# Context halves of the gate tiles in one pass of 512 columns, joined by VectorE at the end of its step

### Which function is being tuned?

```python
h = _rmsnorm(x, norm1_g) * (1 + scale1) + shift1
u = h @ w_in
q, k, v, p_in, c_in, g_in = _split_in(u)
...
gates = jax.nn.sigmoid(g_in + b_gate).reshape(B, L, N_BRANCH, D)
merged = gates[:, :, 0] * y_a + gates[:, :, 1] * y_b + gates[:, :, 2] * y_c
```

### What does the change do?

In the stretch beside the attention the context tile of a unit is no longer summed of three products of 256 columns per piece. The high weights multiply the high and the low half of the context in one matmul of 512 columns, into the two halves of the bank, and the low weights multiply the high half into the first half. ScalarE evicts the first half with the bias as before; VectorE then adds the second half to the staged rows. This addition is VectorE's last work of the same step, and it is what now frees the bank and lets the store go. The function that the context piece now calls existed before and is used in the rear of the kernel:

```diff
--- before.py
+++ after.py
@@ -1108,7 +1108,8 @@
         sem = lambda name: ctx.enter_context(g.nc.semaphore(name))
         self.W = W
         self.staged = ctx.enter_context(g.nc.sbuf_tensor("gate_rows", [P, 2, CHUNKS[0][1]], F32))
-        self.done, self.free, self.stored = sem("gate_done"), sem("gate_free"), (sem("gate_stored0"), sem("gate_stored1"))
+        self.done, self.stored = sem("gate_done"), (sem("gate_stored0"), sem("gate_stored1"))
+        self.free_act, self.free_dve = sem("gate_free_act"), sem("gate_free_dve")
         self.rows = g.nc.dram_tensor("gates", (GATES, P, T), F32, kind="Internal").ap()
 
 
@@ -1117,7 +1118,7 @@
 
     nc = g.nc
     W, staged = G.W, G.staged
-    g_done, g_free, g_stored = G.done, G.free, G.stored
+    g_done, g_stored = G.done, G.stored
     with ExitStack() as ctx:
         sb = lambda name, shape, dt=F32: ctx.enter_context(nc.sbuf_tensor(name, shape, dt))
         KW_ = T + PAST
@@ -1149,6 +1150,10 @@
         times_v, summed_v, olo_ready, out_ready, out_stored = (sem("times_v"), sem("summed_v"), sem("olo_ready"),
                                                                sem("out_ready"), sem("out_stored"))
         NL = LAT // P
+        def g_freed(q):
+
+            return (G.free_dve, q // 3 + 1) if q % 3 == 2 else (G.free_act, q + 1)
+
         def b0(s):
 
             return (s // QT) * NL + min(s % QT, NL)
@@ -1218,7 +1223,7 @@
             def store_gate(q):
                 u, c = q // 3, q % 3
                 a, b = CHUNKS[c]
-                sp.wait_ge(g_free, q + 1)
+                sp.wait_ge(*g_freed(q))
                 sp.dma_start(G.rows[u, :, a:b], staged[:, q % 2, 0:b - a]).then_inc(g_stored[q % 2], 16)
 
             def store_out(h, part):
@@ -1274,11 +1279,14 @@
                     if c == 0:
                         pe.wait_ge(W.lo_ready, MIX + u + 1)
                     if q >= 2:
-                        pe.wait_ge(g_free, q - 1)
+                        pe.wait_ge(*g_freed(q - 2))
                     else:
                         pe.wait_ge(*front.after([n for n in range(len(JOBS)) if n % RING == q][-1]))
                 w = slice(k * P, (k + 1) * P)
-                mm = products(nc, psG[:, q % 2, 0:b - a], W.hi[:, u % 2, w], W.lo[:, u % 2, w], g.AH, g.AL, k, (a, b), k == 0, k == KD - 1)
+                if c == 2:
+                    mm = wide_products(nc, psG[:, q % 2, :], W.hi[:, u % 2, w], W.lo[:, u % 2, w], g.both, k, k == 0, k == KD - 1)
+                else:
+                    mm = products(nc, psG[:, q % 2, 0:b - a], W.hi[:, u % 2, w], W.lo[:, u % 2, w], g.AH, g.AL, k, (a, b), k == 0, k == KD - 1)
                 if k == KD - 1:
                     mm.then_inc(g_done, 1)
 
@@ -1366,7 +1374,7 @@
                 if q >= 2:
                     act.wait_ge(g_stored[q % 2], 16 * (q // 2))
                 col = OFF["b_gate"] + (u % 3) * KD + u // 3
-                nc.scalar.activation(staged[:, q % 2, 0:n], psG[:, q % 2, 0:n], ACT.Identity, bias=g.cols[:, col:col + 1]).then_inc(g_free, 1)
+                nc.scalar.activation(staged[:, q % 2, 0:n], psG[:, q % 2, 0:n], ACT.Identity, bias=g.cols[:, col:col + 1]).then_inc(G.free_act, 1)
 
             def exponential(s):
                 plan = tile_plan(s % QT)
@@ -1495,6 +1503,13 @@
                 dve.wait_ge(olo_ready, len(PARTS) * h + part + 1)
                 nc.vector.tensor_tensor(rows, rows, OLO[:, 0:b - a], ALU.add).then_inc(out_ready, 1)
 
+            def add_lower(u):
+                q = 3 * u + 2
+                part = staged[:, q % 2, 0:CTX]
+                dve.wait_ge(G.free_act, q + 1)
+                nc.vector.tensor_tensor(part, psG[:, q % 2, CTX:2 * CTX], part, ALU.add).then_inc(G.free_dve, 1)
+
+            add_lower(0)
             prepare(0)
             for s in range(STEPS_END + 1):
                 h, n = s // QT, s % QT
@@ -1510,6 +1525,9 @@
                     prepare(h + 1)
                 if h > 0 and n in ROW_STEPS:
                     add_rows(h - 1, n - ROW_STEPS[0])
+                for q in chunks_ending(s - 1):
+                    if q >= 3 and q % 3 == 2:
+                        add_lower(q // 3)
             add_rows(HEADS - 1, 1)
 
         def gpsimd(pool):
@@ -1570,7 +1588,7 @@
                         prepare("v", h + 1)
 
         return Engines(sync, tensor, scalar, vector, gpsimd,
-                       [(g_free, 3 * BESIDE), (g_free, 3 * BESIDE - 1), (summed_v, STEPS)] + [(max_step, 2 * HEADS * NL), (past_ready, STEPS)]
+                       [g_freed(3 * BESIDE - 1), g_freed(3 * BESIDE - 2), (summed_v, STEPS)] + [(max_step, 2 * HEADS * NL), (past_ready, STEPS)]
                        + [(p_lo[0], HEADS * NL), (p_lo[1], STEPS), (summed_v, STEPS)])
```

### What did one profiled run look like?

One profiled execution on the slowest core, in us unless ns is written; L12 is line 12 of the kernel. 1 busy time (PEld: TensorE's weight loads), 2 busy tenths in 40 slices (PEclk: granted clock), 3 DMA queues, 4 the chain that ended last, 5 costly groups with the idle time before them and its releaser, 6 DMA issues.

```text
span 1856.1 us, 26267 instructions
## 1 busy us (share of the span) xinstructions
PE 1835.8 (99%) x9714; PEld 1559.8 (84%) x9714; DVE 1142.4 (62%) x2180; ACT 747.3 (40%) x1412; POOL 500.3 (27%) x378
## 2 busy tenths in 40 slices
PE   8999999999999999999999999999999999999998
PEld 3788888888888888888888888888888888888898
DVE  4799997155555554276317755555444444899984
ACT  5612232355555554454224522222222222545464
POOL 0000000344443442144442244444444441000000
PEclk9999999999999999999999999999999999999999
DMA  8471345454344332755531312321122224866665
GB/s 327 152 232 52 101 132 191 121 135 104 102 106 116 105 99 67 239 177 176 190 130 46 97 63 97 97 97 59 61 75 74 74 74 162 280 213 221 211 212 204
DMA packets 221055, 253.88 MB, mean 137 GB/s; under 512 B 32384, under 2 KB 159872, under 8 KB 219904
## 3 DMA queue, kind: packets, MB, share of 16 engines
q1 hardware_dynamic: 220928, 252.20, 43.1%
HBM read 191.60 MB, written 60.56 MB: 136 GB/s over the span
## 4 chain that ended last, share of the span: by engine, by line
PE 91%; DVE 4%; DMA 2%; issue 1%; ACT 1%; POOL 0%; SPq 0%; ACTq 0%; DVEq 0%
PE ps_all L147 63%; PE ps_all L2440 4%; PE ps_all L2441 4%; PE ps_all L2442 4%; PE ps_all L154 4%; PE ps_all L1325 2%; PE ps_all L157 2%; PE ps_all L1311 2%; DMA wmod_then_mixers<-w_mod_dram 2%; DVE mod_acc L834 1%; PE ps_all L1296 1%; PE ps_all L1302 1%; PE ps_all L542 1%; DVE Y L3120 0%; DVE A_hi_and_lo L3075 0%
## 5 line engine op out<-in xcount | busy, mean ns | idle before, releaser
L147 PE MATMUL ps_all<-A_hi_and_lo,w_hi 128*128 128x512 f32 (+1 forms) x2496 | 688.1, 362 | 2.9 <-ACT gate_rows L1369 0.9
L147 PEld LDWEIGHTS ps_all<-A_hi_and_lo,w_hi 128*128 128x128 f32 x2496 | 434.0, 189 | 64.5 <-DVE A_hi_and_lo L918 1.9
L147 PE MATMUL ps_all<-A_hi_and_lo,w_lo 128*128 128x512 f32 (+1 forms) x1248 | 447.6, 359 | 0.0
L147 PEld LDWEIGHTS ps_all<-A_hi_and_lo,w_lo 128*128 128x128 f32 x1248 | 235.4, 189 | 35.8
L3012 DVE TENSOR_TENSOR quarter<-ps_all,quarter 128x512 f32<-128x512 f32 x140 | 96.5, 689 | 150.0 <-PE ps_all L147 148.0
L2865 POOL TENSOR_TENSOR slot_lo<-w_pair,slot_hi 128x512 fp32r<-128x512 f32 x96 | 129.9, 1379 | 174.2 <-ACT slot_hi L2638 174.2
L147 PE MATMUL ps_all<-A_hi_and_lo,slot_hi 128*128 128x512 f32 x384 | 118.9, 391 | 0.0
L2865 POOL TENSOR_TENSOR w_lo<-w_pair,w_hi 128x512 fp32r<-128x512 f32 x64 | 85.4, 1358 | 112.9 <-ACT w_hi L2638 112.9
L1477 DVE TENSOR_TENSOR PT<-ps_all,PT 128x256 fp32r<-128x256 f32 (+1 forms) x144 | 61.5, 464 | 82.9 <-ACT PT L1388 82.9
L1543 POOL TENSOR_SCALAR prob<-prob,softmax_cols 128x640 f32<-128x640 f32 (+2 forms) x80 | 57.3, 716 | 167.8 <-DVE softmax_cols L1470 167.5
L1376 ACT ACTIVATE prob<-ps_all,softmax_cols 128x256 f32<-128x256 f32 x80 | 37.9, 473 | 129.9 <-DVE softmax_cols L1460 113.1
(11 more groups left out here) (311 smaller groups left out, 3978.5 us busy)
## 6 DMA issues: line engine op xcount, KB each, us to landing
w_raw<-w_in_dram SPq DMA_DIRECT2D x42, 512.0 KB
w_pair<-w_gu_dram SPq DMA_DIRECT2D x20, 1024.0 KB, 5.3
hidden_in<-hidden SPq DMA_DIRECT2D x77, 256.0 KB, 3.4
wmod_then_mixers<-w_mod_dram SPq DMA_DIRECT2D x19, 1024.0 KB, 8.0
hidden<-quarter SPq DMA_DIRECT2D x50, 256.0 KB, 2.0
branch_and_gates<-gates SPq DMA_DIRECT2D x16, 768.0 KB, 4.5
w_down_rows<-w_down_dram SPq DMA_DIRECT2D x44, 256.0 KB, 3.3
gates<-gate_rows SPq DMA_DIRECT2D x42, 256.0 KB, 2.2
```

The source lines that it names most:

```text
L147: mm = nc.tensor.matmul(out, w, a[:, k, cols[0]:cols[1]], start=(first and part == 0), stop=(last and part == 2))
```

### What were the times without the change?

| what | before |
|---|---|
| median of three runs | 1857.55 us |
| the profiled execution | 1857.85 us, span 1856.1 us |
| TensorE (PE) busy | 1835.8 us, 99% of the span, 9714 matmuls |
| VectorE (DVE), ScalarE (ACT), GpSimd (POOL) busy | 62%, 40%, 27% |
| share of TensorE in the chain that ended last | 91% |
| from 420 to 480 us, beside the attention: PE, DVE, ACT, POOL busy | 60.00, 35.08, 36.77, 23.91 us |
| evictions of gate tiles by ScalarE (line 1369) | 63, from 337.2 to 740.6 us |
| TensorE's idle time until one of these evictions | 0.9 us in all, 2 times |
| granted TensorE clock from 360 to 741 us | 1.00 |

### What was predicted before the run?

TensorE, busy 60.00 of every 60.00 us beside the attention, was taken to set the time. With 13 us lost to the late bank and 0.7 us won by the wide form, it predicted 1869 us, between 1859 and 1876.

### Faster or slower?

Run time went up by 1.6%.

The changed kernel takes 1887.07 us (median; 1886.54 to 1888.93) against 1857.26 us before: 29.8 us more, a ratio of 1.0163 (95% interval 1.0153 to 1.0173).

What follows compares the result with a forecast made beforehand.

Steps and rivals of the forecast that it cites:

- the wide form gains next to nothing: Beside the attention, 168 context pieces in the wide form save some 4 ns each, about 0.7 us.
- the later release of the bank stops TensorE: Beside the attention, VectorE's addition gives the bank back later than ScalarE's eviction did; TensorE loses 13 us in all.
- Five tiles: In five units the tile wanting the bank begins second or third piece behind the turning: stops of 2.2 or 1.6 us, 9.2 us.
- Three steps: In three more units VectorE has row additions or a query preparation before the addition: 1 to 2 us each, 4 us.
- the two cases: Tiles beginning soon behind the turning (five units, 9.2 us), or with the step after, behind other VectorE work (three units, 4 us).
- 13 us of stops is what the release costs: Beside the attention, the late bank's stops sum to 13 us lost, moving the end almost one to one.
- The step that failed: The prediction priced the addition's late end only through the bank TensorE waits for; it had no term for the store.
- The way to no loss that the prediction named: VectorE and ScalarE run early enough that the addition is done in time: 1857.0 us; within 0.2% was given 18%.

### Why was the prediction right about the way and wrong about the size?

The main cause of the 29.8 us is the place of VectorE's addition at the end of its step: with the same addition put first in the step, and nothing else changed, the kernel took 1857.72 us, a ratio of 1.0005 (0.9995 to 1.0014) to the kernel before. The place costs on two ways. It frees the PSUM bank late, so that TensorE stops at the tile that reuses it; that alone left the kernel 20.4 us slower, when the stores of the context tiles were moved behind the loads in SyncE's order. And it lets the store go late, which holds up the loads behind it in SyncE's queue; that alone cost 9.0 us on the kernel before.

- **That the wide form gains next to nothing: right.** The prediction put it at 0.7 us, from the time between the starts of two pieces (a piece is one of the eight parts of a tile's sum): 0.36 us in the three products of before, 0.35 us in the wide form, with the same columns streamed. Its 4 ns a piece lie under the last digit of these two rows. After the change a piece repeats after 0.35 us, and with the addition put first no gain can be seen.
- **That the later release of the bank stops TensorE: right, and its sum by the balance of errors.** Predicted were eight stops of 13 us; the trace has eight of 13.4 us, but its parts are others. Five tiles that want the bank soon after TensorE has turned the probabilities of a step were put at 1.6 or 2.2 us each, 9.2 us; they gave 4.1 us, four stops of 0.7 to 1.6 us and one tile without a stop. Three steps in which VectorE has row additions or a query preparation ahead of the addition were put at 1 to 2 us each, 4 us; such steps gave 7.1 us in stops of 3.54, 3.15 and 0.43 us. In the first of these VectorE's query preparation waits for ScalarE's query split, which itself waited 2.00 us for its load, as it had waited 1.91 us before the change. In the second ScalarE does a weight split of 1.06 us ahead of the row copy that VectorE's row addition waits for; by the kernel's schedule this tile fits neither of the two cases, since it begins soon after the turning in the very step that has the row addition. The eighth stop, 2.13 us at the end of the stretch, was not foreseen: there the last addition stands behind a row addition while the tiles of the next stage want the bank.
- **That 13 us of stops is what the release costs: too small.** The sum counted idle time at full speed. Behind the longer stops the granted clock was lower, 0.83 in the 10 us in which the one of 3.54 us ended, and a piece of three products of 512 columns took 1.28 us in place of 0.68. Worked out from the granted clock in stretches of 10 us, the clock cost some 6.8 us in the changed kernel, behind the stops of both causes. The late bank alone came to 20.4 us: 13.7 us in stops, some 5.1 us of clock by the same working, and 1.6 us that was not traced further.
- **The step that failed: that the bank was the only thing the addition gives back.** The diff makes the store wait for the addition too, and the prediction has no term for it, 9 to 10 us put at nothing. SyncE issues its work in order, so a store that waits to the end of VectorE's step holds the weight and key loads behind it: one such store started 3.96 us behind ScalarE's eviction, against 0.02 us before the change, and the load of the next weights 0.38 us behind the store. ScalarE's waits for weights rose from 3.8 to 14.2 us; ScalarE stands in the attention's chain, and six stops of TensorE, 8.1 us in all, followed at the scores and at the turning of the probabilities. With only the store made late, on the kernel before, the kernel took 1865.60 us and ScalarE waited 13.0 us for weights; with the store put behind the loads in the changed kernel, these stops were gone and it took 1877.05 us, 10 us less.
- **The way to no loss that the prediction named** was that the additions end in time where they stand. They did not. What does bring it, the addition as the first work, was not considered: there it follows ScalarE's eviction directly. Its 1857.72 us is near the 1857.0 us that were named for no loss, but against the 1856.61 us of the kernel before on the same chip it shows no gain.

### What carries over to other kernels?

When a signal moves to another engine or to another place in a step, list all its waiters: here TensorE waited for the bank and SyncE for the store, and the second, with no compute of its own, cost 9.0 us through the loads queued behind it. Work that frees a buffer is best tried right behind what it depends on: here the same 21 additions cost nothing that shows as the first work of VectorE's step, and nearly 30 us as the last. A stop of the engine that sets the end is to be priced above its idle time where the rows behind it show a lower clock. And a wait that the trace of before already shows, as the 1.91 us of the query split, belongs in the sum of what will stand behind it.

### What did the runs show of the hardware?

- The granted clock did not fall behind every stop: in the changed kernel it was 1.00 from 670 to 690 us, with a stop of 1.58 us that ended at 675.85, and 0.83 from 770 to 780 us, behind a stop of 2.13 us that ended at 770.87.
- When only the store was made late, on the kernel before, by an in-place multiply of 128x256 on VectorE, this multiply took 0.28 us in the median, and once 2.51 us, beside a GpSimd subtraction of 2.39 us (the timeline of that run, POOL's split of the weights and VectorE's multiply):

```profile
658.15 2.39 POOL L1529 TENSOR_TENSOR w_lo<-w_raw,w_hi 128x1024 fp32r<-128x1024 f32 x1
658.18 2.51 DVE L1503 TENSOR_SCALAR gate_rows<-gate_rows 128x256 f32<-128x256 f32 x1
```

  The Trainium skill ("SBUF — State Buffer", section "SBUF: two separate sides") says that VectorE, in some of its forms, and GpSimd share a port pair that whichever starts first holds for its whole instruction while the other waits; these two rows agree, the multiply ending 0.15 us behind the subtraction. The addition of the changed kernel, which reads PSUM for one operand, never took more than 0.425 us when it was put first.
